# A mixture-of-experts layer on one core: router logits in four column groups, another order of loads and a moved bias table in the prologue

## The edit

- SyncE: the order of the loads at the start is another (x tiles 1 and 2 behind wm and scale_b, the constants from C_TRI on behind all x tiles). The first expert's weights are loaded in two halves of 1 MB each, which stand behind the stores of tiles 0 to 5; piece 3 follows the last tile. Since each piece is now two transfers, the waits for `s_raw` count 32 for a job in place of 16 (not shown).
- TensorE: `logits` writes four groups of 32 rows of the bank, group k % 4 for step k; `turn_logits` multiplies by a 0/1 matrix that adds the four groups as it turns them. Its columns come from the constant `K_SEL`, whose lower half is now filled too.
- ScalarE copies 128 rows with a bias that is zero below row 32.
- VectorE: `fixed_parts` moved from behind residual(0) to tile 4.
- POOL: the zero rows and the bias table moved behind its last tile.

```diff
-        rb = sb("rb", [EXPERTS, 1])
+        rb = sb("rb", [P, 1])
...
-        lgt = place("lgt", [EXPERTS, P], F32, 62 * kb)
+        lgt = place("lgt", [P, P], F32, 62 * kb)
...
@@ -313,38 +314,43 @@
 
         @block.sync
         def _(sp):
-            def load_weights(e, load):
+            def load_weights(e, load, halves=(0, 1)):
                 if load < GU // 2:
                     src = w_gu[e, :, load * 2 * COLS:(load + 1) * 2 * COLS]
                 else:
                     src = w_dn[e, :, (load - GU // 2) * 2 * COLS:(load - GU // 2 + 1) * 2 * COLS]
-                sp.dma_start(raw[:, load], src.rearrange("(k p) n -> p k n", p=P)).then_inc(s_raw[load], 16)
-
-            sp.dma_start(x_t[:, 0], x[0:P, :]).then_inc(s_x[0], 16)
+                src = src.rearrange("(k p) n -> p k n", p=P)
+                for half in halves:
+                    part = slice(half * 4, half * 4 + 4)
+                    sp.dma_start(raw[:, load, part], src[:, part]).then_inc(s_raw[load], 16)
+
+            def load_x(i):
+                sp.dma_start(x_t[:, i], x[i * P:(i + 1) * P, :]).then_inc(s_x[i], 16)
+
+            load_x(0)
             sp.dma_start(cc[:, 0:C_TRI], consts[:, 0:C_TRI]).then_inc(s_band, 16)
             sp.dma_start(halo_band, halo.rearrange("p (g n) -> p g n", n=HALO)).then_inc(s_halo_in, 16)
             for i in range(NT - 1):
                 sp.dma_start(halo_x[i * REACH:(i + 1) * REACH, :], x[(i + 1) * P - REACH:(i + 1) * P, :])\
                   .then_inc(s_halo_in, 16)
             sp.dma_start(kc[:, :], keep).then_inc(s_keep, 16)
-            sp.dma_start(x_t[:, 1], x[P:2 * P, :]).then_inc(s_x[1], 16)
             sp.dma_start(wm[:, :, :], w_mix.rearrange("(k p) n -> p k n", p=P)).then_inc(s_wm, 16)
             sp.dma_start(scale_b[:, :], mix_scale.to_broadcast((P, D))).then_inc(s_wm, 16)
-            sp.dma_start(x_t[:, 2], x[2 * P:3 * P, :]).then_inc(s_x[2], 16)
-            sp.dma_start(cc[:, C_TRI:C_END], consts[:, C_TRI:C_END]).then_inc(s_kc, 16)
+            load_x(1)
+            load_x(2)
             for i in range(2):
                 sp.dma_start(gb1[:, i], ln1[i:i + 1, :].to_broadcast((P, D))).then_inc(s_gb, 16)
             sp.dma_start(rw[:, :, :], router_w.rearrange("(k p) n -> p k n", p=P)).then_inc(s_rw, 16)
-            sp.dma_start(rb[:, :], router_b.rearrange("o e -> e o")).then_inc(s_rw, 16)
+            sp.wait_ge(s_rb, 1)
+            sp.dma_start(rb[0:EXPERTS, :], router_b.rearrange("o e -> e o")).then_inc(s_rw, 16)
             for i in range(3, NT):
-                sp.dma_start(x_t[:, i], x[i * P:(i + 1) * P, :]).then_inc(s_x[i], 16)
+                load_x(i)
+            sp.dma_start(cc[:, C_TRI:C_END], consts[:, C_TRI:C_END]).then_inc(s_kc, 16)
 
             sp.wait_ge(s_zero, 1)
             zeros = x_rows[:, 1]
             sp.dma_start(x1_rows[SEQ:SEQ + P, :], zeros).then_inc(s_own, 16)
             sp.dma_start(x1_rows[SEQ + P:SEQ + SLOTS, :], zeros[0:TAIL]).then_inc(s_own, 16)
-            load_weights(0, 0)
-            load_weights(0, 1)
             for i in range(2):
                 sp.dma_start(b_raw[i * EXPERTS:(i + 1) * EXPERTS, :], b_dn).then_inc(s_b_raw, 16)
             sp.dma_start(bias_next[:, :], biases[0]).then_inc(s_bias, 16)
...
@@ -354,9 +360,12 @@
                 sp.dma_start(x1_rows[i * P:(i + 1) * P, :], x1_t[:, i % 2]).then_inc(s_st[i % 2], 16)
                 sp.wait_ge(s_ax, i + 1)
                 sp.dma_start(sum_rows[i * P:(i + 1) * P, :], sum_t[:, i % 2]).then_inc(s_st[i % 2], 16)
-                if i in (3, 7):
-                    sp.wait_ge(s_res, 2 * i + 2)
-                    load_weights(0, i // 4 + 2)
+                if i < 6:
+                    if i == 4:
+                        sp.wait_ge(s_res, 8)
+                    load_weights(0, i // 2, (i % 2,))
+            sp.wait_ge(s_res, 2 * NT)
+            load_weights(0, 3)
             sp.wait_ge(s_gx, NT)
             load_weights(0, 4)
 
...
@@ -455,14 +464,14 @@
                 for k in range(KD):
                     if k % 4 == 0:
                         pe.wait_ge(s_trc[k // 4], i + 1)
-                    last = pe.matmul(rank_bank[0:EXPERTS, 0:P], rw[:, k], x1_cols[:, k],
-                                     start=k == 0, stop=k == KD - 1)
+                    o = k % 4 * EXPERTS
+                    last = pe.matmul(rank_bank[o:o + EXPERTS, 0:P], rw[:, k], x1_cols[:, k], start=k < 4, stop=k >= 4)
                 last.then_inc(s_lg, 1)
 
             def turn_logits(i):
                 pe.wait_ge(s_lgc, i + 1)
-                pe.transpose(dispatch_bank[:, i * EXPERTS:(i + 1) * EXPERTS], lgt[:, :], ident[0:EXPERTS, 0:EXPERTS])\
-                  .then_inc(s_back, 1)
+                pe.matmul(dispatch_bank[:, i * EXPERTS:(i + 1) * EXPERTS], lgt[:, :], kc[:, K_SEL:K_SEL + EXPERTS],
+                          start=True, stop=True).then_inc(s_back, 1)
 
             pe.wait_ge(s_band, 16)
             windows(0)
...
@@ -644,7 +653,7 @@
                     ac.wait_ge(s_back, i)
                 else:
                     ac.wait_ge(s_rw, 32)
-                ac.activation(lgt[:, :], rank_bank[0:EXPERTS, 0:P], ACT.Identity, bias=rb[:, :]).then_inc(s_lgc, 1)
+                ac.activation(lgt[:, :], rank_bank[:, 0:P], ACT.Identity, bias=rb[:, :]).then_inc(s_lgc, 1)
 
             copy_diff(0)
             copy_diff(1)
...
@@ -756,6 +765,7 @@
                 ve.tensor_scalar(m[:, 17:18], m[:, 12:13], m[:, 16:17], -1.0, ALU.mult, ALU.mult).then_inc(s_nrm, 1)
 
             ve.memset(x_rows[:, 1], 0.0).then_inc(s_zero, 1)
+            ve.memset(rb[:, :], 0.0).then_inc(s_rb, 1)
             ve.memset(b_raw[2 * EXPERTS:P, :], 0.0).then_inc(s_zero, 1)
             ve.wait_ge(s_halo, 1)
             for h in range(2):
...
@@ -803,7 +813,6 @@
                 ve.tensor_copy(x1_cols[:, 4:8].rearrange("p a b -> p (a b)"), tb[1]).then_inc(s_trc[1], 1)
 
             residual(0)
-            fixed_parts()
             ve.wait_ge(s_gb, 32)
             for i in range(1, NT + 2):
                 if i <= NT:
...
@@ -812,6 +821,8 @@
                     copy_x1(i - 2)
                 if i <= NT:
                     times_g(i - 1)
+                if i == 4:
+                    fixed_parts()
                 if i < NT:
                     residual(i)
 
...
@@ -984,24 +995,23 @@
         @block.gpsimd
         def _(po):
 
-            po.wait_ge(s_zero, 1)
-            for part, m in ((0, P), (1, TAIL)):
-                po.dma_start(sum_rows[SEQ + part * P:SEQ + part * P + m, :], x_rows[0:m, 1]).then_inc(s_sum[part], 16)
             po.wait_ge(s_gb, 32)
             for i in range(NT):
                 po.wait_ge(s_gx, i + 1)
                 po.tensor_tensor(x1_t[:, i % 2], x1_t[:, i % 2], gb1[:, 1], ALU.add).then_inc(s_x1, 1)
-                if i == 3:
-                    po.wait_ge(s_b_raw, 32)
-                    po.wait_ge(s_keep, 16)
-                    po.wait_ge(s_x1, i + 1)
-                    po.tensor_copy(bias_rows[:, :], b_raw[:, :]).then_inc(s_b_rows, 1)
-                    po.wait_ge(s_b_rows, 1)
-                    po.tensor_tensor(b_raw[:, :], b_raw[:, :], bias_rows[:, :].bitcast(F32), ALU.subtract).then_inc(s_b_rows, 1)
-                    po.wait_ge(s_b_rows, 2)
-                    rest = slice(EXPERTS, 2 * EXPERTS)
-                    po.tensor_copy(bias_rows[rest, :], b_raw[rest, :]).then_inc(s_b_rows, 1)
-                    po.wait_ge(s_b_rows, 3)
+            po.wait_ge(s_zero, 1)
+            for part, m in ((0, P), (1, TAIL)):
+                po.dma_start(sum_rows[SEQ + part * P:SEQ + part * P + m, :], x_rows[0:m, 1]).then_inc(s_sum[part], 16)
+            po.wait_ge(s_b_raw, 32)
+            po.wait_ge(s_keep, 16)
+            po.wait_ge(s_x1, NT)
+            po.tensor_copy(bias_rows[:, :], b_raw[:, :]).then_inc(s_b_rows, 1)
+            po.wait_ge(s_b_rows, 1)
+            po.tensor_tensor(b_raw[:, :], b_raw[:, :], bias_rows[:, :].bitcast(F32), ALU.subtract).then_inc(s_b_rows, 1)
+            po.wait_ge(s_b_rows, 2)
+            rest = slice(EXPERTS, 2 * EXPERTS)
+            po.tensor_copy(bias_rows[rest, :], b_raw[rest, :]).then_inc(s_b_rows, 1)
+            po.wait_ge(s_b_rows, 3)
             po.wait_ge(s_kc, 16)
             po.wait_ge(s_keep, 16)
             po.wait_ge(s_zero, 5)
...
@@ -1144,7 +1154,7 @@
         own, QUARTERS * own_tail, np.full((P, 1), 1), np.full((P, 1), QUARTERS),
         own, QUARTERS * own_tail + row // TAIL,
         np.tile(SLOTS * np.arange(MORE + 2)[None], (P, 1)),
-        (row % EXPERTS == col[:, :EXPERTS]) & (row < 2 * EXPERTS)], 1).astype(f)
+        row % EXPERTS == col[:, :EXPERTS]], 1).astype(f)
     assert keep.shape == (P, K_END)
     assert JOBS <= T_ENDS - 1 and (MORE + 1) * SLOTS >= SEQ
     return np.ascontiguousarray(consts), np.ascontiguousarray(keep), halo
```

(7 more changed lines are left out.)

## The program it belongs to

```python
# mixer: four feature groups, windows of 2, 4, 8 and 16 tokens
diff = window_sum / count - x                       # per group of 256 features
h = concat([diff[g] @ pool_w[g] for g in range(4)]) * pool_scale
x1 = layer_norm(ALPHA * x + h, mix_ln_g, mix_ln_b)  # ALPHA = 2 ** 0.25

logits = x1 @ router_w + router_b                   # 1024 x 32
top_vals, top_idx = top_k(logits, 4)
gates = softmax(top_vals)

# expert e on the rows routed to it
h = xb @ w_gu[e] + b_gu[e]
g, up = min(h[..., 0::2], 7.0), clip(h[..., 1::2], -7.0, 7.0)
y = ((up + 1.0) * g * sigmoid(1.702 * g)) @ w_dn[e] + b_dn[e]

out = layer_norm(ALPHA * x1 + sum(gate * y), ffn_ln_g, ffn_ln_b)
```

## Baseline

| quantity | value |
|---|---|
| time, median of 3 runs | 1638.2 us (1635.87 to 1640.63) |
| the profiled execution: its time, its span | 1637.45 us, 1635.1 us |
| TensorE (PE) busy over the span | 1549.1 us, 95% |
| chain that ended last: share of PE | 93% |
| DMA rate of the core, 0 to 20 us and 20 to 40 us | 320 and 394 GB/s |
| PE busy, 40 to 60 us | 20.00 of 20 us, granted clock 1.00 |
| PE busy, 90 to 105 us and 105 to 120 us | 3.58 us at clock 0.65, 5.27 us at clock 0.50 |
| sixteen `mix` instructions of one tile from 35.55 us on | 3.46 us |
| POOL's longest wait for VectorE's routing (L857) | 13.3 us |
| first expert matmuls (L538) in the chain | start at 118.53 us |

### One profiled run, no edit

How to read it: one execution, slowest core, us unless ns; L and a number is a source line. 1 busy time by engine, 2 the same in 40 slices (tenths; PEclk the granted TensorE clock), 3 DMA queues, 4 the chain that set the end, 5 groups by cost and what they waited for, 6 DMA issues and landing times.

```text
span 1635.1 us, 45280 instructions
## 1 busy us (share of the span) xinstructions
PE 1549.1 (95%) x18242; PEld 1419.4 (87%) x18242; DVE 828.6 (51%) x1674; ACT 589.2 (36%) x1044; POOL 365.8 (22%) x588
## 2 busy tenths in 40 slices
PE   7949999999999999999999999999999999999970
PEld 6839988899988899988888999889999999999970
DVE  4655444455444455444445554445555555555546
ACT  2523332333333333333333333334444443443432
POOL 1321111122211212221121222212222222222214
PEclk9969999999999999999999999999999999999995
DMA  9567776798777799888888988889999999999935
GB/s 357 216 248 239 268 238 237 283 337 298 269 267 264 288 314 322 283 280 280 275 298 304 340 288 281 278 279 335 337 333 337 334 336 334 340 336 337 337 92 205
DMA packets 230171, 475.21 MB, mean 291 GB/s; under 512 B 12032, under 2 KB 17520, under 8 KB 230144
## 3 DMA queue, kind: packets, MB, share of 16 engines
q1 hardware_dynamic: 214112, 430.90, 72.9%
q0 software_dynamic: 16032, 43.92, 10.7%
HBM read 439.27 MB, written 35.52 MB: 290 GB/s over the span
## 4 chain that ended last, share of the span: by engine, by line
PE 93%; DVE 2%; DMA 1%; ACT 1%; POOL 1%; issue 1%; SPq 0%; POOLq 0%; DVEq 0%
PE pair L538 59%; PE pair L557 7%; PE pair L555 7%; PE pair L556 7%; PE pair L570 4%; PE pair L524 2%; PE pair L437 1%; PE pair L551 1%; PE pair L510 1%; DVE fin L969 1%; PE pair L566 1%; PE pair L412 1%; PE pair L458 1%; ACT fin L626 1%; DMA scale_b<-mix_scale 1%
## 5 line engine op out<-in xcount | busy, mean ns | idle before, releaser
L538 PE MATMUL pair<-x_cols,raw 128*64 128x128 f32 (+3 forms) x13824 | 972.4, 279 | 0.9 <-ACT x_cols L668 0.9
L538 PEld LDWEIGHTS pair<-x_cols,raw 128*64 128x64 f32 (+1 forms) x13824 | 957.6, 149 | 13.9 <-issue 12.1
L935 DVE TENSOR_SCALAR inner<-pair,bias_cur 128x160 f32<-128x160 f32 x256 | 98.0, 383 | 583.9 <-PE pair L538 583.5
L921 DVE TENSOR_TENSOR w_parts<-raw,w_parts 128x2048 fp32r<-128x2048 f32 x128 | 292.8, 2287 | 90.1 <-ACT w_parts L714 90.1
L702 ACT ACTIVATE sig<-inner 128x160 f32<-128x160 f32 x256 | 85.6, 334 | 601.7 <-DVE inner L935 601.7
L714 ACT ACTIVATE w_parts<-raw 128x2048 fp32r<-128x2048 f32 x128 | 244.1, 1907 | 122.1 <-DMA raw<-w_dn 83.5
L555 PE MATMUL pair<-w_parts,act_parts 128*128 128x512 f32 x512 | 202.7, 396 | 0.0
L557 PE MATMUL pair<-w_parts,act_parts 128*128 128x512 f32 x512 | 200.2, 391 | 0.0
L556 PE MATMUL pair<-w_parts,act_parts 128*128 128x512 f32 x512 | 199.6, 390 | 0.0
L1093 POOL CAST select<-kc 128x128 fp32r x32 | 9.3, 289 | 684.6 <-PE pair L570 487.8
L1067 POOL DMA_INDIRECT sum_rows<-y_rows,idx_cur x66 | 105.7, 1601 | 79.1 <-ACT y_rows L681 45.7
(11 more groups left out here) (140 smaller groups left out, 928.1 us busy)
## 6 DMA issues: line engine op xcount, KB each, us to landing
raw<-w_gu SPq DMA_DIRECT2D x128, 2048.0 KB, 13.1
raw<-w_dn SPq DMA_DIRECT2D x64, 2048.0 KB, 13.1
x_t<-x SPq DMA_DIRECT2D x8, 512.0 KB, 6.3
x_rows<-x_t SPq DMA_DIRECT2D x8, 512.0 KB, 2.7
sum_rows<-y_rows SPq DMA_DIRECT2D x8, 512.0 KB, 3.2
fin<-sum_rows SPq DMA_DIRECT2D x8, 512.0 KB, 6.4
out<-fin SPq DMA_DIRECT2D x8, 512.0 KB, 2.6
gb<-ln SPq DMA_DIRECT2D x4, 512.0 KB, 11.6
```

The costliest lines, as they stand in the source:

```text
L538: last = pe.matmul(ub[r][c:c + group, t * SLOTS:t * SLOTS + width], w[:, k, t, c:c + group], x_cols[:, k, 0:width], start=t == 0 and k == ...
L921: ve.tensor_tensor(w_parts[:, 1, n % PARTS], raw[:, GU // 2 + h, k0:k0 + 4], w_parts[:, 0, n % PARTS].bitcast(F32), ALU.subtract).then_inc ...
L935: ve.tensor_scalar(g, gate, bias(u), LIMIT, ALU.add, ALU.min).then_inc(s_in, 1)
```

## Forecast, written ahead of the run

The prediction took TensorE as busy without a gap in the prologue's tiles and as the job loop's bound; 2 + 6.5 + 1.3 - 1.2 - 0.1 - 0.5 = 8.0 us off 1638.2 gave 1630.2 us, range 1625.5 to 1636.

## Measured

The edit hardly moved the run time (-0.25%).

The changed kernel takes 1633.71 us (median of 15 runs, 1631.76 to 1635.72) against 1637.62 us before (15 runs, 1635.87 to 1640.63). The ratio is 0.9975 with a 95% interval of 0.9968 to 0.9982: 4.1 us less, between 2.9 and 5.2 us. The profiled execution took 1632.68 us with a span of 1630.8 us.

A forecast was written before the change was run, and what follows sets the result against it.

The forecast's parts named there:

- The logits fall by 1.3 us a tile, five of them 6.5 us: Prologue tiles: sixteen logits instructions fall from 1.93 to about 0.6 us; five precede the last mix, 6.5 us less.
- TensorE then waits about 1.2 us for POOL before the last mix: Prologue tiles: with a shorter period TensorE waits for POOL's x_t, 1.2 us taken off the gain.
- The head gives 2 us, since scale_b lands earlier: Before mix(0): 512 KB and 640 KB leave the transfers ahead of scale_b, up to 3.6 us, of which 2 us kept.
- The last tile's logits give 1.3 us: End of the tiles: the shorter logits of the last tile give another 1.3 us.
- The bias table behind the last tile may cost 0.5 us: Behind the tiles: POOL's bias table and zero rows, about 6 us, should be hidden; sharing may cost 0.5 us.
- The way in which it might have come out slower: First gather: waits for late zero rows and for weights 8 to 10 us longer; about 1640 us, chance of slower 0.03.

## Looking back

### Why the prediction was right, and where it was too large

**The main cause.** The kernel is 4.1 us faster because sixteen instructions of the router logits, spread over four column groups, take 0.57 us a tile where they took 1.86 us, and because the first 4 MB of the first expert's weights no longer stand ahead of the stores of the tiles but are spread between them. Neither part does it alone. With the logits alone in column groups the kernel took 1637.13 us against 1638.02 us (ratio 0.9993, 0.9984 to 1.0002). With all the rest and the old logits it took 1638.02 us (ratio 1.0000). With the two parts alone it took 1632.21 us against 1637.69 us (ratio 0.9971, 0.9959 to 0.9984), the whole gain. That the weights come in halves of 1 MB is not what counts as far as these runs tell: in whole pieces of 2 MB between the stores the changed kernel took 1633.88 us against 1637.69 us (ratio 0.9978, 0.9969 to 0.9987).

**Forecast and outcome.** The forecast was 1630.2 us with a range of 1625.5 to 1636, and faster by 8.0 us. The time of 1633.71 us lies in the range; the gain is half of the sum. In the trace the tiles gave 5.4 us and the head 0.1 us; the last tile took 0.5 us back, the steps from there to the first expert matmul gave 0.3 us, and the first job took 0.8 us back. Term by term:

- *The logits fall by 1.3 us a tile, five of them 6.5 us.* This held once the weights stood elsewhere: the period fell from 8.74 to 7.43 us. The Trainium skill, TensorEngine Tiling (Array Packing), Theoretical Speedup, gives a speedup of up to 4 for a dimension of at most 32. This case has 1.86 / 0.57 = 3.3.
- *TensorE then waits about 1.2 us for POOL before the last mix.* This held: the wait for POOL's tile 5 was 1.41 us, 1.2 us more than before.
- *The weights' new place has no term.* This was the gap in the reasoning, and that the change moved the weights too, so that the term came out right, was luck. The sum took TensorE as the only limit of the tiles and gave the placement nothing, while the 6.5 us hung on it. The trace of before had the sign: x_t of tile 2 waited 2.32 us for a store, with 0.83 us of slack behind it. With the logits changed alone the store of tile 0 took 8.83 us to land and held up TensorE, and so did that of tile 4 with 7.11 us. The Trainium skill, DMA: Bandwidth & Descriptors, Queues, rings and completion order, says that each DMA engine takes the descriptors of a ring in order; by that, a store waits for what stands ahead of it on the same engines. The trace agrees: 8.83 us for the store behind 4 MB, and in both traces of the changed kernel no x_t waits for a store.
- *The head gives 2 us, since scale_b lands earlier.* This failed. The scaling of wm did start 2.97 us earlier, at 13.80 us, but the window matmuls of tile 1, windows(1), which run ahead of the first mix, had to wait for x tile 1 until 15.06 us, and TensorE went on behind that wait at a clock of 0.58: these matmuls took 4.04 us, where the same work for tile 2 took 2.21 us at the full clock. The first mix so started at 19.35 us, before at 19.12 us. In five traces with the new order of loads it started between 19.16 and 20.20 us, in three with the old order between 19.11 and 19.25 us. That it ended 1.66 us earlier in the first trace is the clock's doing (3.51 us for 5.41 us): a second trace of the changed kernel had it end at 24.42 us, and the kernel with the logits and the weights' place alone, whose order of loads is the old one, at 22.97 us.
- *The last tile's logits give 1.3 us.* This failed too. From the transposes of tile 7 to the first top-8 it took 4.07 us before and 4.56 us after, 0.49 us worse, a miss of 1.8 us. The granted clock there fell from 1.00 to 0.50, because TensorE, with shorter logits, was busy 2.61 of the 8.1 us between the last mix and this stretch, where it had been busy 5.19 of 8.2 us. The transposes took 1.97 us for 1.09 us. With the old logits back in the changed kernel TensorE was busy 5.18 of 8.2 us and the clock stayed at 1.00, and with matmuls that nobody reads in TensorE's waits the stretch took 3.24 us. The Trainium skill, TensorE: Matmul & The Clock Gate, Part 1: The HAM clock gate, puts it as "the default state is throttled, and activity releases the throttle"; the trace agrees.
- *The third mix, mix(2), and the transposes of tile 0 as before (the sum had no term for them).* In the first trace they took 1.56 us more, at half clock, and the second trace has the like. In the kernel with the two parts alone and in the one with the weights in whole pieces they ran at full clock, so this too is in part chance. With unread matmuls ahead of them they ran at full clock as well; one trace cannot show that the matmuls did it.
- *The bias table behind the last tile may cost 0.5 us.* It cost nothing: from the first top-8 to the last router instruction (`per<-rank`) VectorE took 9.00 us before and 8.99 us after, and POOL still waited 7.8 us for it.
- *The first job.* The first expert matmul started 5.26 us earlier, and by the first matmul with `select`, in the same job, 4.5 us were left (155.3 and 150.8 us). TensorE's clock rose about 3.1 us after the first expert matmul before and about 4.6 us after it now. The forecast had nothing on this, and no run tests it.

The way in which it might have come out slower, zero rows that land late and hold up the first gather, did not occur. The gather took 3.67 us in the chain, before 3.95 us.

### What to carry to other kernels

Before a stage is made faster, read what the engines off the chain wait for in it: a wait that has 0.8 us of slack (here x_t for a store behind 4 MB of weights) is the next limit once the period falls by 1.3 us. Here the bulk prefetch had to stand between and behind the small stores that free a buffer, not ahead of them. And where TensorE gets less to do, look at its granted clock behind that point: part of the time saved can come back as half-speed work at the next dependent step.

### What the runs showed of the hardware that was not expected

- Thirty-two-column float32 matmuls in four column groups followed each other every 36 ns (16 in 0.57 us, 128 columns of moving data), alone in one group every 116 ns.
- The half clock on the short run of work behind a wait cost 1.3 us at the last tile (4.56 or 4.57 us in five traces, 3.24 us with unread matmuls in the waits). In the head the same code met it at different points in two traces, and the first expert matmul started at 113.27 and 115.06 us. The two whole executions differed by 2.3 us.
- VectorE's product x_t took 1.82 and 2.06 us, not 1.23 us, for tile 4 in the two kernels with short logits in which POOL still built the bias table at tile 3. A copy of that table on POOL ran beside it for 0.74 and 0.98 us, and x_t took 0.59 and 0.83 us more. No run isolates this.
